# Moving one weight rounding to GpSimd and half a scaling to VectorE in the head of a hybrid mixer kernel

## The chip, the cores and the metric

The kernel runs on one core of a Trainium2 chip. The metric is the device time in microseconds of one execution; less is better. The engines are TensorE (PE: matrix products and transposes, into PSUM), VectorE (DVE), ScalarE (ACT), GpSimd (POOL) and SyncE (SP, which here only issues loads and stores). Each has its own instruction queue, worked off in order; semaphores join them.

## The reference

One layer: `x + rmsnorm_post(mixer(rmsnorm_pre(x)))`, with x of 512 tokens by 2048 channels, float32. What matters here is the input norm and the projection:

```python
h = rmsnorm(x, pre_norm_g[l])                     # 512 x 2048
proj = jnp.einsum('btd,dn->btn', h, w_in[l])      # 2048 -> 7168 columns
q, fz, iv, gate_a, u, ug, gate_b = jnp.split(proj, split_pts, axis=-1)
o_a = hgrn2_mixer(q, fz, iv, lower_bounds[l], hg_norm_g[l]) * silu(gate_a)
o_b = conformer_conv(u, ug, dw_kernel[l], ...) * silu(gate_b)
y = concatenate([o_a, o_b]) @ w_out[l]
x = x + rmsnorm(y, post_norm_g[l])
```

## The kernel before, in words

Products are done in split precision. Every operand is split into a rounded part ("hi", type fp32r) and the remainder ("lo", the value minus hi), and hi·hi + hi·lo + lo·hi are added in PSUM. Weights come in units of 1024 rows by 128 columns (a tile of 128 x 1024 in `w_raw`, ring of four slots). For each unit ScalarE writes the rounded `w_hi` (`hi_unit`, line 661) and counts `hi_done`; GpSimd subtracts it to get `w_lo` (`lo_unit`, line 527) and counts `lo_done`.

The program text of an engine is its order of work. The head, which is the only part that the change touches, goes as follows.

- SyncE loads x's tiles 0 and 1 (128 tokens each, in halves), then the units 0, 2 and 1 (`FIRST = (0, 2, 1, 3)`), then x's tiles 2 and 3, unit 3, and small parameters. Later loads into a ring slot wait on `lo_done`.
- For a tile of x the sum of squares is taken (tiles 0, 1 and 3 on ScalarE, with a part of tile 1 on VectorE; tile 2 on VectorE, line 1124), ScalarE makes the reciprocal root (`x_root`), and the tile is scaled in two halves of 1024: tiles 0 to 2 on VectorE (line 1095, semaphore `x_scaled`), tile 3 on ScalarE (line 731, `x_scaled3`).
- TensorE first runs 20 warming products (`keep_warm`, line 1616), then transposes tile 0's channel blocks 0 to 11 (line 1629), runs 5 more warming products, and transposes the same blocks of tile 1. Tiles 0 and 1 are the first half of the tokens, 2 and 3 the second.
- From each transposed block (128 channels x 256 tokens in PSUM) ScalarE writes `h_hi` (line 696) and VectorE `h_lo` (line 1099). There are 16 blocks for each half.
- TensorE multiplies (line 1647, `half_products`). Part 0 is w_hi·h_hi, part 1 w_hi·h_lo, part 2 w_lo·h_hi. First units 0 and 2 in part 0, blocks 0 to 3 and 4 to 7 in turn; then the transposes of blocks 12 to 15; part 1 of both; part 2 of both; then unit 1 with its three parts; unit 3's parts 0 and 1; the transposes of tiles 2 and 3, blocks 0 to 11; unit 3's part 2; and then all four units for the second half.

ScalarE's order in the head is: sums of tiles 0 and 1, unit 0, h_hi blocks 0 to 3, unit 2, h_hi 4 to 11, unit 1, h_hi 12 to 15, the sum of tile 3, two roots, unit 3, tile 3's two scalings, h_hi of the second half. VectorE's is: scalings of tiles 0 and 1, h_lo 0 to 11, tile 2's sum, h_lo 12 to 15, tile 2's two scalings, h_lo of the second half.

Of the kernel before, what the change touches and what calls it, by code (L numbers as in the profile page):

```python
# [27 lines left out]
def build_layer(nc, x, pre_norm_g, post_norm_g, w_in, lb_logits, hg_norm_g, dw_kernel, dw_bias,  # L28
                conv_ln_g, conv_ln_b, w_out, out):
    fp32, fp32r, i8 = mybir.dt.float32, mybir.dt.float32r, mybir.dt.int8  # L30
    ALU, ACT, AX = mybir.AluOpType, mybir.ActivationFunctionType, mybir.AxisListType
    ds = bass.ds
    P = 128
    _, T, D = x.shape
    W_A = lb_logits.shape[1]
    W_B = dw_bias.shape[1]
# [4 lines left out]
    HK = KT // 2  # L41
    TT = T // P
    UW = HK * P
    RING = 4
# [3 lines left out]
    WARM = 20  # L48
    FIRST = (0, 2, 1, 3)
# [7 lines left out]
    for j in range(1, J):  # L57
        conv = [(name, j, half) for name in ("UG", "U") for half in range(2)]
        vals_now = [("V",) + step for step in V_STEPS[4 * (j - 1):4 * j]]
        first, then = (vals_now, conv) if j == 1 else (conv, vals_now)  # L60
# [119 lines left out]
    with ctx:  # L180
        def sb(name, shape, dt=fp32):
            return ctx.enter_context(nc.sbuf_tensor(name, shape, dt))

        def sems(names):
            return [ctx.enter_context(nc.semaphore(n)) for n in names.split()]
# [4 lines left out]
        w_raw = sb("w_raw", [P, RING * UW])  # L190
        w_hi = sb("w_hi", [P, RING * UW], fp32r)
        w_lo = sb("w_lo", [P, RING * UW], fp32r)
        mix = sb("mix", [P, KT * T])
# [52 lines left out]
        rst = sb("rst", [P, 2 * TT])  # L246
# [9 lines left out]
        def x_pair(th, k):  # L256

            return bank(2 + (k // 2) % 6)[:, (k % 2) * 2 * P:(k % 2 + 1) * 2 * P]

        def h_pair(h, th, k):  # L260

            return h[:, (th * KT + k) * 2 * P:(th * KT + k + 1) * 2 * P]
# [4 lines left out]
        (gain_in, par_in, res_in, stored) = sems("gain_in par_in res_in stored")  # L267
        x_in = sems("x_in0a x_in0b x_in1a x_in1b x_in2 x_in3")
        raw_in = sems("raw_in0 raw_in1 raw_in2 raw_in3")
        (hi_done, lo_done, unit_done) = sems("hi_done lo_done unit_done")  # L270
        (pool_c, ident_ready, masks_ready, par_t, par_ready, lb_v, lb_s) = sems(
            "pool_c ident_ready masks_ready par_t par_ready lb_v lb_s")
        (gain_t, gain_col, eps_ready, x_ss, x_rst, x_scaled, x_tr, x_hi, x_lo, x_sq, x_ln) = sems(
# [83 lines left out]
        def x_tr_count(th, k):  # L357

            return k // 4 + 1 if th == 0 else KT // 4 + k // 4 + 1
# [146 lines left out]
        def _(pool):  # L506
            g = nc.gpsimd
# [14 lines left out]
            def lo_unit(n, s, r):  # L522

                if not (isinstance(n, int) and n < RING):
                    pool.wait_ge(hi_done, n + 1)
                a = slice(s * UW, (s + 1) * UW)
                g.tensor_tensor(w_lo[:, a], w_raw[:, r * UW:(r + 1) * UW], w_hi[:, a].bitcast(fp32), ALU.subtract).then_inc(lo_done, 1)  # L527
# [64 lines left out]
                            w_in[0, 2 * P * block:2 * P * (block + 1), ds(col, 512)].rearrange("(k p) c -> p k c", p=P),  # L592
                            accum_op=ALU.add).then_inc(v_added[u], 16)

            for at, n in enumerate(FIRST):
                pool.wait_ge(hi_done, at + 1)
                lo_unit(n, n, n)
            for u in range(HU - 1):
                v_add_weights("P5", u)
# [38 lines left out]
            for u in range(HU):  # L638
                q = RAW["P7", u]
# [9 lines left out]
        def _(act):  # L649
            A = nc.scalar.activation  # L650

            def hi_unit(n, slot, q, first=False, squares=None, raw=None):

                raw = slot if raw is None else raw
                act.wait_ge(raw_in[raw], 16 * (q + 1))
                if squares is not None:
                    act.wait_ge(norm_done, squares)
                if not first:
                    act.wait_ge(unit_done, n - RING + 1)
                a = slice(slot * UW, (slot + 1) * UW)  # L660
                A(w_hi[:, a], w_raw[:, raw * UW:(raw + 1) * UW], ACT.Copy).then_inc(hi_done, 1)  # L661

            def softplus_of_abs(src, tmp, sem, base):

# [10 lines left out]
            def x_root(tt, sums):  # L675

                act.wait_ge(x_ss, sums)
                A(rst[:, tt:tt + 1], ssq[:, tt:tt + 1], ACT.Ln, scale=1.0 / D, bias=EPSB).then_inc(x_ln, 1)
                act.wait_ge(x_ln, tt + 1)
                A(rst[:, tt:tt + 1], rst[:, tt:tt + 1], ACT.Exp, scale=-0.5).then_inc(x_rst, 1)  # L680
# [12 lines left out]
            def x_hi_part(th, k):  # L693

                act.wait_ge(x_tr, x_tr_count(th, k))
                A(h_pair(h_hi, th, k), x_pair(th, k), ACT.Copy, scale=gcol[:, k:k + 1]).then_inc(x_hi, 1)
# [14 lines left out]
            x_stats_halves(0)  # L711
            x_stats_shared(1)
            hi_unit(0, 0, 0, first=True)
            act.wait_ge(gain_col, 1)
            for k in range(4):
                x_hi_part(0, k)
            hi_unit(2, 2, 0, first=True)
            for k in range(4, 12):
                x_hi_part(0, k)
            hi_unit(1, 1, 0, first=True)  # L720
            for k in range(12, KT):
                x_hi_part(0, k)
# [1 line left out]
            A(gates[:, D:2 * D], mix[:, 3 * D:4 * D], ACT.Square, accum_out=ssq[:, 3:4]).then_inc(x_ss, 1)  # L724
            x_root(2, 3)
            x_root(3, 3)
            hi_unit(3, 3, 0, first=True)
            act.wait_ge(x_rst, 4)
            for half in range(2):
                a = mix[:, 3 * D + half * UW:3 * D + (half + 1) * UW]  # L730
                A(a, a, ACT.Copy, scale=rst[:, 3:4]).then_inc(x_scaled3, 1)
            for k in range(KT):
                x_hi_part(1, k)

# [238 lines left out]
            squares = [0]  # L973
# [106 lines left out]
        def _(dve):  # L1080
# [6 lines left out]
            def x_scale(tt):  # L1087
                for half in range(2):
                    x_scale_half(tt, half)

            def x_scale_half(tt, half):

                dve.wait_ge(x_rst, tt + 1)
                a = mix[:, tt * D + half * UW:tt * D + (half + 1) * UW]
                V.tensor_scalar(a, a, rst[:, tt:tt + 1], None, ALU.mult).then_inc(x_scaled, 1)

            def x_lo_part(th, k):
                dve.wait_ge(x_hi, KT * th + 2 * (k // 2) + 2)
                V.scalar_tensor_tensor(h_pair(h_lo, th, k), x_pair(th, k), gcol[:, k:k + 1], h_pair(h_hi, th, k).bitcast(fp32),
                                       ALU.mult, ALU.subtract).then_inc(x_lo, 1)  # L1100
# [25 lines left out]
            for k in range(12, KT):  # L1126
                x_lo_part(0, k)
            x_scale(2)
            for k in range(KT):
                x_lo_part(1, k)  # L1130

# [455 lines left out]
            for tt in range(TT):  # L1587
                a = slice(TT + tt, TT + tt + 1)
                V.tensor_reduce(rst[:, a], ssq[:, tt * CHUNKS + 1:(tt + 1) * CHUNKS], AX.X, ALU.add).then_inc(y_ssum, 1)
            dve.wait_ge(y_ssum, TT)  # L1590
            for tt in range(TT):
                a = slice(TT + tt, TT + tt + 1)
# [15 lines left out]
        def _(pe):  # L1608
# [4 lines left out]
            def keep_warm(n):  # L1613

                for _ in range(n):
                    mm(OB[:, 3 * P:], ident[:, :], ident[:, :], start=True, stop=True)  # L1616
# [5 lines left out]
            def x_transposes(th, tt, k0, k1, mark):  # L1622

                for k in range(k0, k1):
                    if k % HK == 0 and tt == 3:
                        pe.wait_ge(x_scaled3, k // HK + 1)
                    elif k % HK == 0:
                        pe.wait_ge(x_scaled, 2 * tt + k // HK + 1)
                    ins = nc.tensor.transpose(x_pair(th, k)[:, (tt % 2) * P:(tt % 2 + 1) * P],
                                              mix[:, tt * D + k * P:tt * D + (k + 1) * P], ident[:, :])  # L1630
                    if mark and k % 4 == 3:
                        ins.then_inc(x_tr, 1)

            def half_products(n, th, part, k0, k1):

                b, half = n // 2, n % 2
                v = slice(th * T // 2, (th + 1) * T // 2)
                for k in range(k0, k1):
                    kt = half * HK + k
                    w = (w_lo if part == 2 else w_hi)[:, n * UW + k * P:n * UW + (k + 1) * P]  # L1640
                    h = h_pair(h_lo if part == 1 else h_hi, th, kt)
                    if n < 2:
                        if part == 0:
                            pe.wait_ge(x_hi, KT * th + kt + 1)
                        if part == 1:
                            pe.wait_ge(x_lo, KT * th + kt + 1)
                    ins = mm(bank(b)[:, v], w, h, start=part == 0 and kt == 0, stop=part == 2 and kt == KT - 1)  # L1647
                return ins

            pe.wait_ge(gain_col, 1)  # L1650
            x_transposes(0, 0, 0, 12, False)
            keep_warm(WARM // 4)
            x_transposes(0, 1, 0, 12, True)


            for k in (0, 4):
                for n in (0, 2):
                    pe.wait_ge(hi_done, FIRST.index(n) + 1)
                    half_products(n, 0, 0, k, k + 4)
            pe.wait_ge(x_lo, 4)  # L1660
            x_transposes(0, 0, 12, KT, False)
# [5 lines left out]
                pe.wait_ge(lo_done, FIRST.index(n) + 1)  # L1667
                half_products(n, 0, 2, 0, HK)
            for n in (1, 3):
                pe.wait_ge(hi_done, FIRST.index(n) + 1)  # L1670
                half_products(n, 0, 0, 0, HK)
                half_products(n, 0, 1, 0, HK)
                if n == 3:
                    for k0 in range(0, 12, 4):
                        x_transposes(1, 2, k0, k0 + 4, False)
                        x_transposes(1, 3, k0, k0 + 4, True)
                pe.wait_ge(lo_done, FIRST.index(n) + 1)
                half_products(n, 0, 2, 0, HK)
# [62 lines left out]
            for n in range(RING, N_HEAD):  # L1741
# [3 lines left out]
                name, j, half = UNITS[n]  # L1745
# [106 lines left out]
            for s in range(OUT_U):  # L1852
                n = N_OUT + s
# [58 lines left out]
```

## Time and profile before

| | |
|---|---|
| median of 3 runs | 859.86 us (859.55 to 860.05) |
| the profiled execution | 859.81 us |
| its span (first to last instruction) | 858.1 us |
| TensorE busy | 845.8 us (99%) |
| VectorE busy | 644.8 us (75%) |
| ScalarE busy | 446.9 us (52%) |
| GpSimd busy | 402.7 us (47%) |
| mean granted clock of TensorE | 0.997 |

The span is what the trace holds; 1.7 us of the execution lie around it. A busy time is the sum of the instructions' times, without the instructions that issue DMAs or wait.

### The profile page before, as it was taken

The page shows a single profiled execution, that of the slowest core. Times are in us where ns is not written, and L with a number is a line of the kernel's source. Part 1 is how long each engine was busy: PE and PEld are TensorE (multiplying, and loading weights), DVE is VectorE, ACT ScalarE, POOL GpSimd, SP SyncE. Part 2 cuts the span into 40 slices and gives each one's busy share as a digit, 9 for nine tenths or more (in the row PEclk, how much of TensorE's full clock was granted, in tenths as well). Part 3 has the DMA queues.
Part 4 walks back from the last instruction along what each step waited for, and adds up shares of the span by engine and source line. Part 5 has one row for each costly group of instructions (what it writes and reads, how often), then busy time and mean ns, then how long its engine had stood idle before and what let it go on. Part 6 is the DMA issues. An engine that isn't in the chain of part 4 may idle for free.

```text
span 858.1 us, 12144 instructions
## 1 busy us (share of the span) xinstructions
PE 845.8 (99%) x4162; PEld 709.7 (83%) x4162; DVE 644.8 (75%) x1033; ACT 446.9 (52%) x692; POOL 402.7 (47%) x209
## 2 busy tenths in 40 slices
PE   8999999999999999999999999999999999999996
PEld 7978888888888888888888888888888888888885
DVE  4668789998989994957758496684947893787557
ACT  7854444453432366646646564574656842554442
POOL 3588778799746345242533425244243444032000
PEclk9999999999999999999999999999999999999998
DMA  9999976879405224141331324223231256888945
GB/s 309 249 208 250 241 148 159 201 168 209 123 26 147 83 65 123 51 122 50 98 98 49 98 66 118 60 80 91 63 108 49 79 165 198 223 146 171 268 198 196
DMA packets 127135, 119.15 MB, mean 139 GB/s; under 512 B 3408, under 2 KB 102009, under 8 KB 124537
## 3 DMA queue, kind: packets, MB, share of 16 engines
q1 hardware_dynamic: 117289, 88.24, 33.7%
q0 software_dynamic: 9056, 25.17, 15.9%
q10 hardware_dynamic: 752, 5.25, 1.6%
q8 instruction: 22, 0.36, 0.2%
q14 instruction: 16, 0.13, 0.0%
HBM read 103.96 MB, written 4.19 MB: 126 GB/s over the span
## 4 chain that ended last, share of the span: by engine, by line
PE 96%; ACT 1%; DVE 1%; POOL 1%; issue 0%; DVEq 0%; POOLq 0%; ACTq 0%
PE banks L1704 19%; PE banks L1706 19%; PE banks L1705 19%; PE banks L1737 6%; PE banks L1738 6%; PE banks L1736 6%; PE banks L1849 3%; PE banks L1848 3%; PE banks L1847 3%; PE banks L1647 2%; PE banks L1768 1%; PE banks L1758 1%; PE banks L1616 1%; PE banks L1774 1%; PE banks L1802 1%; PE banks L1777 1%
## 5 line engine op out<-in xcount | busy, mean ns | idle before, releaser
L527 POOL TENSOR_TENSOR w_lo<-w_raw,w_hi 128x1024 fp32r<-128x1024 f32 x122 | 309.6, 2547 | 320.1 <-ACT w_hi L661 300.0
L1704 PE MATMUL banks<-h_hi,w_hi 128*128 128x512 f32 x736 | 291.2, 396 | 0.7 <-POOL w_lo L527 0.7
L1706 PE MATMUL banks<-h_hi,w_lo 128*128 128x512 f32 x736 | 286.7, 390 | 0.0
L1705 PE MATMUL banks<-h_lo,w_hi 128*128 128x512 f32 x736 | 286.5, 389 | 0.0
L1166 DVE SCALAR_TENSOR_TENSOR banks<-work,tap,banks 128x512 f32<-128x512 f32 x238 | 179.8, 755 | 7.9
L1704 PEld LDWEIGHTS banks<-h_hi,w_hi 128*128 128x128 f32 x736 | 138.3, 188 | 29.2 <-POOL w_lo L527 1.1
L1706 PEld LDWEIGHTS banks<-h_hi,w_lo 128*128 128x128 f32 x736 | 138.1, 188 | 29.1
L1705 PEld LDWEIGHTS banks<-h_lo,w_hi 128*128 128x128 f32 x736 | 138.3, 188 | 28.1 <-issue 0.5
L661 ACT ACTIVATE w_hi<-w_raw 128x1024 fp32r<-128x1024 f32 x105 | 110.5, 1052 | 92.8 <-PE banks L1706 51.9
L1847 PE MATMUL banks<-w_hi,h_hi 128*128 128x512 f32 x128 | 50.8, 397 | 0.0
L1849 PE MATMUL banks<-w_hi,h_lo 128*128 128x512 f32 x128 | 49.9, 390 | 0.0
L1848 PE MATMUL banks<-w_lo,h_hi 128*128 128x512 f32 x128 | 49.8, 389 | 0.0
L1736 PE MATMUL banks<-w_hi,sides 128*128 128x512 f32 x128 | 49.8, 389 | 0.0
L1737 PE MATMUL banks<-w_lo,sides 128*128 128x512 f32 x128 | 49.8, 389 | 0.0
L1738 PE MATMUL banks<-w_hi,sides 128*128 128x512 f32 x128 | 49.8, 389 | 0.0
L1004 ACT ACTIVATE w_hi<-w_raw 128x1024 fp32r<-128x1024 f32 x24 | 25.1, 1056 | 34.5 <-PE banks L1849 21.1
L1517 DVE TENSOR_TENSOR w_lo<-w_raw,w_hi 128x1024 fp32r<-128x1024 f32 x22 | 26.8, 1223 | 20.2 <-ACT w_hi L1004 20.2
L557 POOL TENSOR_TENSOR w_lo<-gates,w_hi 128x1024 fp32r<-128x1024 f32 x12 | 31.5, 2624 | 12.6 <-ACT w_hi L758 12.6
L1736 PE MATMUL banks<-w_hi,h_hi 128*128 128x512 f32 x96 | 37.4, 389 | 0.0
L1737 PE MATMUL banks<-w_lo,h_hi 128*128 128x512 f32 x96 | 37.4, 389 | 0.0
L1738 PE MATMUL banks<-w_hi,h_lo 128*128 128x512 f32 x96 | 37.3, 389 | 0.0
L1397 DVE COPY_PREDICATED work<-mask,banks 128x192 f32<-128x192 int8 (+2 forms) x48 | 14.6, 304 | 27.6 <-PE banks L1768 20.2
(232 smaller groups left out, 1305.0 us busy)
## 6 DMA issues: line engine op xcount, KB each, us to landing
w_raw<-in_w_in SPq DMA_DIRECT2D x112, 512.0 KB, 3.8
w_raw<-in_w_out SPq DMA_DIRECT2D x32, 512.0 KB, 5.0
gates<-in_w_in POOLq DMA_DIRECT2D x12, 512.0 KB, 7.7
work<-in_w_out POOLq DMA_DIRECT2D x12, 512.0 KB, 10.2
work<-h_hi POOLq DMA_DIRECT2D x4, 1024.0 KB, 9.8
work<-h_lo POOLq DMA_DIRECT2D x4, 1024.0 KB, 10.3
mix<-in_x ACTq DMA_DIRECT2D x4, 1024.0 KB, 9.9
out_y<-mix SPq DMA_DIRECT2D x3, 1024.0 KB, 3.9
```

Source lines behind the costliest of these rows:

```text
L527: g.tensor_tensor(w_lo[:, a], w_raw[:, r * UW:(r + 1) * UW], w_hi[:, a].bitcast(fp32), ALU.subtract).then_inc(lo_done, 1)
L661: A(w_hi[:, a], w_raw[:, raw * UW:(raw + 1) * UW], ACT.Copy).then_inc(hi_done, 1)
L1166: V.scalar_tensor_tensor(dst, src, tp[:, w:w + 1], acc, ALU.mult, ALU.add).then_inc(tap_done, 1)
L1704: mm(o, wh, hh, start=kt == 0, stop=False)
L1705: mm(o, wh, hl, start=False, stop=False)
L1706: ins = mm(o, wl, hh, start=False, stop=kt == KT - 1)
L1736: mm(bank(b + n), ah, w_hi[:, w], start=first, stop=False)
L1737: mm(bank(b + n), ah, w_lo[:, w], start=False, stop=False)
L1738: ins = mm(bank(b + n), al, w_hi[:, w], start=False, stop=last)
L1847: mm(o, ah, w_hi[:, w], start=first and k == 0, stop=False)
L1848: mm(o, ah, w_lo[:, w], start=False, stop=False)
L1849: ins = mm(o, al, w_hi[:, w], start=False, stop=last and k == 1)
```

## The change

Four things are done in the head, and the semaphores are fitted to them.

- Unit 2 (the second of `FIRST`) is rounded by GpSimd, with a `tensor_copy` ahead of its subtracts, as soon as the unit has landed. It counts a new semaphore, `second_hi`. ScalarE no longer rounds it; to keep the count of `hi_done`, ScalarE waits for `second_hi` before unit 3 and then adds 2.
- ScalarE thus writes h_hi blocks 0 to 11 in one row.
- Tile 3's second half is scaled by VectorE, behind tile 2's two halves; ScalarE scales the first half only.
- The 5 warming products between the transposes of tile 0 and those of tile 1 are gone.

```diff
-            for at, n in enumerate(FIRST):
-                pool.wait_ge(hi_done, at + 1)
+            n = FIRST[1]
+            pool.wait_ge(raw_in[n], 16)
+            g.tensor_copy(w_hi[:, n * UW:(n + 1) * UW], w_raw[:, n * UW:(n + 1) * UW]).then_inc(second_hi, 1)
+            for n, ready, done in zip(FIRST, (hi_done, second_hi, hi_done, hi_done), (1, 1, 2, RING)):
+                pool.wait_ge(ready, done)
                 lo_unit(n, n, n)
...
-            for k in range(4):
-                x_hi_part(0, k)
-            hi_unit(2, 2, 0, first=True)
-            for k in range(4, 12):
+            for k in range(12):
                 x_hi_part(0, k)
             hi_unit(1, 1, 0, first=True)
...
-            hi_unit(3, 3, 0, first=True)
+            act.wait_ge(second_hi, 1)
+            hi_unit(3, 3, 0, first=True, units=2)
             act.wait_ge(x_rst, 4)
-            for half in range(2):
-                a = mix[:, 3 * D + half * UW:3 * D + (half + 1) * UW]
-                A(a, a, ACT.Copy, scale=rst[:, 3:4]).then_inc(x_scaled3, 1)
+            a = mix[:, 3 * D:3 * D + UW]
+            A(a, a, ACT.Copy, scale=rst[:, 3:4]).then_inc(x_scaled3, 1)
...
             x_scale(2)
+            x_scale_half(3, 1)
...
-                    if k % HK == 0 and tt == 3:
-                        pe.wait_ge(x_scaled3, k // HK + 1)
+                    if k == 0 and tt == 3:
+                        pe.wait_ge(x_scaled3, 1)
                     elif k % HK == 0:
-                        pe.wait_ge(x_scaled, 2 * tt + k // HK + 1)
+                        pe.wait_ge(x_scaled, 2 * tt + k // HK + (0 if tt == 3 else 1))
...
             x_transposes(0, 0, 0, 12, False)
-            keep_warm(WARM // 4)
             x_transposes(0, 1, 0, 12, True)
...
-                    pe.wait_ge(hi_done, FIRST.index(n) + 1)
+                    pe.wait_ge(second_hi if n == FIRST[1] else hi_done, 1)
                     half_products(n, 0, 0, k, k + 4)
...
-                pe.wait_ge(hi_done, FIRST.index(n) + 1)
+                pe.wait_ge(hi_done, 2 if n == FIRST[2] else RING)
```

## Rows read from the trace of the kernel before

**Rows 1.** The page, busy time of TensorE, its share and instructions.

```profile
PE 845.8 (99%) x4162; PEld 709.7 (83%) x4162; DVE 644.8 (75%) x1033; ACT 446.9 (52%) x692; POOL 402.7 (47%) x209
```

**Rows 2.** The chain that ended last, 8 to 60 us: start, us, what.

```profile
12.08 1.12 PE banks L1616 x10
...
15.30 0.95 ACT w_hi L661
...
16.30 2.32 PE banks L1647 x12
```

**Rows 3.** Timeline of ScalarE, 8 to 31 us: start, us, instruction.

```profile
13.73 1.57 ACT L696 ACTIVATE h_hi<-banks,work 128x256 fp32r<-128x256 f32 x4 [1.17 <-PE banks L1629]
...
16.12 3.04 ACT L696 ACTIVATE h_hi<-banks,work 128x256 fp32r<-128x256 f32 x8
...
21.34 2.03 ACT L724 ACTIVATE gates<-mix 128x2048 f32<-128x2048 f32 x1
...
24.35 1.04 ACT L661 ACTIVATE w_hi<-w_raw 128x1024 fp32r<-128x1024 f32 x1
25.30 2.17 ACT L731 ACTIVATE mix<-mix,rst 128x1024 f32<-128x1024 f32 x2
```

**Rows 4.** Timeline of GpSimd, 8 to 44 us.

```profile
12.72 2.37 POOL L527 TENSOR_TENSOR w_lo<-w_raw,w_hi 128x1024 fp32r<-128x1024 f32 x1 [10.66 <-ACT w_hi L661]
...
20.19 4.52 POOL L527 TENSOR_TENSOR w_lo<-w_raw,w_hi 128x1024 fp32r<-128x1024 f32 x1 [1.47 <-ACT w_hi L661]
...
39.25 2.41 POOL L527 TENSOR_TENSOR w_lo<-w_raw,w_hi 128x1024 fp32r<-128x1024 f32 x1 [3.00 <-ACT w_hi L661]
```

**Rows 5.** Timeline of VectorE, parts of 11 to 42 us.

```profile
11.37 1.41 DVE L1095 TENSOR_SCALAR mix<-mix,rst 128x1024 f32<-128x1024 f32 x2
...
17.01 3.22 DVE L1099 SCALAR_TENSOR_TENSOR h_lo<-banks,work,h_hi 128x256 fp32r<-128x256 f32 x8 [0.74 <-ACT h_hi L696]
20.15 2.28 DVE L1124 CUSTOM_DVE_ANT_0 gates<-mix 128x2048 f32<-128x2048 f32 x1
...
39.90 1.79 DVE L1141 TENSOR_TENSOR lbw<-lbw 128x8 f32<-128x8 f32 x1
```

**Rows 6.** Timeline of TensorE, parts of 18 to 57 us.

```profile
25.08 1.12 PE L1647 MATMUL banks<-h_hi,w_lo 128*128 128x256 f32 x8
...
27.96 2.78 PE L1629 MATMUL banks<-ident,mix 128*128 128x128 f32 x24
30.50 1.19 PE L1647 MATMUL banks<-h_hi,w_lo 128*128 128x256 f32 x8
...
56.27 0.50 PE L1704 MATMUL banks<-h_hi,w_hi 128*128 128x512 f32 x1 [0.73 <-POOL w_lo L527]
```

**Rows 7.** Two issues of SyncE, then the DMA view: size, us to landing.

```profile
3.47 1.91 SPq L403 DMA_DIRECT2D w_raw<-in_w_in  x1
w_raw<-in_w_in SPq DMA_DIRECT2D x1, 512.0 KB, 9.8
...
11.24 0.43 SPq L447 DMA_DIRECT2D mix<-in_x  x1
mix<-in_x SPq DMA_DIRECT2D x1, 1024.0 KB, 8.9
```

**Rows 8.** GpSimd's groups by form: busy us, mean ns.

```profile
L609 POOL MEMSET work<- 128x512 f32 x1 | 0.5, 514 | 0.0
...
L516 POOL MEMSET ones<- 128x128 f32 x1 | 0.2, 204 | 0.3 <-POOLq L1901 0.3
```

**Rows 9.** Busy time by stage: PE, PEld, DVE, ACT, POOL, granted clock, DMA.

```profile
9.00:10.20 1.20, 0.06 (x1) 0.03 (x1) 1.07 (x4) 1.20 (x3) 0.00 (x0) 1.00 1.10 329
...
14.50:16.30 1.80, 1.24 (x5) 0.57 (x4) 1.66 (x4) 1.80 (x5) 0.58 (x1) 1.00 0.99 414
...
850.00:851.00 1.00, 0.13 (x1) 0.00 (x0) 0.45 (x2) 0.81 (x3) 0.00 (x0) 1.00 0.00 0
...
853.00:854.00 1.00, 0.00 (x0) 0.00 (x0) 1.00 (x3) 0.00 (x0) 0.00 (x0) 0.70 0.91 367
```

More of the change, by code:

```diff
@@ L269, in build_layer @@
         raw_in = sems("raw_in0 raw_in1 raw_in2 raw_in3")
-        (hi_done, lo_done, unit_done) = sems("hi_done lo_done unit_done")
+        (hi_done, lo_done, unit_done, second_hi) = sems("hi_done lo_done unit_done second_hi")
         (pool_c, ident_ready, masks_ready, par_t, par_ready, lb_v, lb_s) = sems(
@@ L650, in _, with hi_unit @@
             A = nc.scalar.activation
-            def hi_unit(n, slot, q, first=False, squares=None, raw=None):
+            def hi_unit(n, slot, q, first=False, squares=None, raw=None, units=1):
                 raw = slot if raw is None else raw
@@ L660, in hi_unit @@
                 a = slice(slot * UW, (slot + 1) * UW)
-                A(w_hi[:, a], w_raw[:, raw * UW:(raw + 1) * UW], ACT.Copy).then_inc(hi_done, 1)
+                A(w_hi[:, a], w_raw[:, raw * UW:(raw + 1) * UW], ACT.Copy).then_inc(hi_done, units)
             def softplus_of_abs(src, tmp, sem, base):
```

## The prediction

> **What bounds the kernel now.** I read the page first, then the chain of waits that ended last, then the timelines of the five engines over the first 60 us, then the DMA issues and the granted clock. TensorE is busy for 99% of the span [rows 1]. So the kernel is TensorE's stream with a few holes; an edit pays only if it closes a hole, takes work out of the stream, or opens a new hole. Nothing behind 60 us is touched, and TensorE waits only once between 30 and 60 us, 0.73 us ahead of 56.27 [rows 6], at the end of a chain that starts from the second half's transposes and so moves with them. What TensorE has gained by its transposes of tiles 2 and 3 (27.96 us [rows 6]) is therefore the gain of the kernel.
>
> In the head the chain is: five warming products, 12.08 to 13.20; tile 1's transposes; ScalarE's rounding of h, four pieces from 13.73 [rows 3]; ScalarE's rounding of the second unit's weights (unit 2), 15.30 to 16.25, for which TensorE waits until 16.30; products; and from there TensorE without a hole [rows 2].
>
> **Part 1, the warming products.** Tile 1's first half is scaled by the first of the two pieces that begin at 11.37; two take 1.41 with a small overlap, so it is ready at about 12.12 and the other half at 12.78 [rows 5]. The transposes start at 12.15 in place of 13.20, and their ninth comes at about 13.0, behind the second half. Gain 1.05 us. ScalarE's piece 0 of h moves from 13.73 to 12.68, just behind unit 0's rounding, whose remainder GpSimd began at 12.72 [rows 4].
>
> **Part 2, unit 2 off ScalarE.** The chain's 0.95 us goes [rows 2]: twelve pieces follow one another, 1.57 + 3.04 us, to 17.3 in place of 19.1 or so [rows 3]. TensorE would be 1.05 + 0.95 = 2.0 us early: unit 1's third part (its lo products) would be wanted at 25.08 - 2.0 = 23.1 [rows 6].
>
> **What GpSimd's copy costs.** The weights of unit 2 land at 3.47 + 9.8 = 13.27 us [rows 7]. No GpSimd copy is in the trace. From below: a memset that writes 512 elements takes 0.51 and one of 128 takes 0.20 [rows 8], 0.81 ns an element, hence 0.93 us for 1024. From above: its subtract, which reads two operands, takes 2.37 [rows 4]. A copy reads one operand; I take 1.1, near the writer and near ScalarE's 1.04 for the same rounding [rows 3], since a second operand is what a copy lacks. It is ready at 14.4, while TensorE finishes unit 0's first four products at about 14.4: hidden. If it cost 2.4, TensorE would wait until 15.7 and be some 0.6 us later there.
>
> **What is queued behind it.** GpSimd now does copy, lo of unit 0, lo of unit 2, lo of unit 1, lo of unit 3, in one queue. Before, lo of unit 0 began at 12.72 [rows 4]; now it begins at 14.4. And VectorE's sum of squares of tile 2 (line 1124, two operands from SBUF, 2.28 us) stands in the same place. Before, it began at 20.15 and GpSimd's subtract, begun at 20.19, took 4.52 and ended 2.28 after VectorE's end [rows 4, 5]: they exclude each other. The other way round, VectorE's product of 8 columns took 1.79 us from 39.90, ending as GpSimd's subtract of 39.25 to 41.66 ended [rows 4, 5]. The eight pieces of line 1099 from 17.01, which read PSUM and one SBUF operand, kept 0.40 each beside a subtract: no conflict [rows 5].
>
> The Trainium skill, SBUF — State Buffer, section Who interferes with whom, has this as an exclusive lock on a port pair, held for a whole instruction, the second to issue being blocked. The rows agree (4.52 against 2.37); by it the sum is the one below.
>
> So with GpSimd continuously busy from 13.27: copy 1.1 and a hand-over of 0.05 (ScalarE's end 16.25 to TensorE 16.30 [rows 2]) to 14.42; two subtracts of 2.37 to 19.16. VectorE's twelve lo pieces end at about 18.4 (two rounded pieces at 13.5, then 12 x 0.40); its sum then waits for lo of unit 2, runs 19.16 to 21.44, and lo of unit 1 follows, 2.37, to 23.81. TensorE gets it at 23.86 where it wanted it at 23.1: a new wait of 0.8 us. Net 25.08 - 23.86 = 1.2 us early.
>
> In between: lo of unit 0 (16.8) and of unit 2 (19.2) precede their uses (19.2 and 20.2). VectorE's last four pieces of the first half run 21.4 to 23.1, in step with TensorE's use of them (22.6 to 23.1).
>
> The Trainium skill, GPSIMD Engine Reference, section 3 Performance versus the Vector engine, puts one-operand bodies at 1.03 cycles an element; as an estimate that is 0.88 us for 1024, and by it the gain would be 1.4 us. No row of this trace has such a copy.
>
> **Part 3, half of tile 3's scaling.** Tile 3 of x lands at 11.24 + 8.9 = 20.1 [rows 7], so ScalarE's sum over it moves only from 21.34 to 20.15, and unit 3's rounding ends at 24.2 in place of 25.4 [rows 3]. Its new wait for the copy (14.4) costs nothing. ScalarE scales the first half to 25.3; VectorE scales tile 2 and the second half of tile 3: free at 23.1, blocked by lo of unit 1 until 23.8, three pieces of 0.7 [rows 5] to 26.0. TensorE wants tile 2 at 27.96 - 1.2 = 26.8 and tile 3's second half at about 28. Before, both halves were ready at 27.5, 0.5 us ahead of 27.96. So this part gains nothing by itself; it costs nothing while VectorE ends before 28; without it ScalarE would end at 26.4, still in time. Lo of unit 3, blocked until 26.0, ends at 28.4; TensorE wants it at 30.50 - 1.2 = 29.3 [rows 6].
>
> SP's queue: its load for slot 0 waits for lo of unit 0, now at 16.8 in place of 15.1, but it stands behind SP's parameter loads, which end later than that; the next waits for lo of unit 1 and moves 0.9 earlier. No cost.
>
> **Sum.** -1.05 - 0.95 + 0.8 = -1.2 us. The profiled execution has 859.81 us with span 858.10; the median of the runs is 859.86. I forecast 858.6.
>
> **Rivals.**
> (A) *The sum of squares is starved.* GpSimd's next subtract is already queued when lo of unit 2 ends; it may take the port first. Then lo of unit 1 runs 19.2 to 21.5, the sum 21.5 to 23.8, the last four lo pieces 23.8 to 25.4, and TensorE's second part of unit 1 ends at 25.6 in place of 25.08: +0.5 us, 860.3. For it: nothing on GpSimd stands between the two subtracts, both inputs are ready. Against: VectorE asks 0.8 us sooner. It becomes slower by 0.2% with a copy of over 2.3 us beside it: 861.6. 0.15.
> (B) *The copy costs as much as a subtract.* GpSimd's row moves back by 1.3: 25.1, hence +0.1 us, 859.9. For it: no copy was measured here; against: one operand. 0.13.
> (C) *VectorE breaks into a running subtract.* Lo of unit 2 ends at 21.5, TensorE stalls 1.1 us there, lo of unit 1 at 23.8 no longer limits (24.4): -0.7, 859.1. VectorE's wait from 39.90 to 41.69 speaks against it [rows 5]. 0.07.
> (D) *The clock falls.* Without the warming products TensorE is thinly used from 13.4 to 16.4. At 1.2 GHz some 4 us of stream would take 2 to 4 us more: 861 to 863. Against: granted clock stayed 1.00 (2.4 GHz) with a hole of 1.14 us in 9.00 to 10.20, and at 1.24 busy of 1.80 in 14.50 to 16.30; it fell only in 853 to 854, after work had ended at 850.1 [rows 9]. 0.05.
> (E) *GpSimd isn't limiting* because the copy is quick and the later hole at 56.27 closes too: up to 2.0 us, 857.8. GpSimd's serial work puts the copy's part at 1.4 us at most, so the rest must come from that hole. 0.07.
> The main case: 0.53, own range 858.4 to 858.9.
>
> **How the numbers follow.** A measurement tells about 0.2% (1.7 us) from no change. Faster: E and a remainder, 0.08. Slower: D and the worse end of A, 0.09. Within: 0.83. The range 858.1 to 860.4 takes in the main case, A, B and C, and leaves out D, most of E and A's far end.
>
> **What would show it.** Tile 1's transposes at 12.15; unit 2's copy on GpSimd from 13.3 to 14.4; the sum of squares long or late, and lo of unit 1 ending near 23.8; TensorE idle 0.8 us for it; tiles 2 and 3 transposed at 26.8; clock 1.00. I'd be wrong if lo of unit 1 isn't what TensorE waits for, if the copy is far from 1.1 us, or if the 1.2 us at 27.96 doesn't arrive at 60 us.

## The result and the profile after

| | before | after |
|---|---|---|
| median of 20 runs each | 859.38 us (859.09 to 860.32) | 858.23 us (857.97 to 858.98) |
| profiled execution, span | 858.1 us | 856.8 us |
| TensorE busy | 845.8 us | 845.0 us |

The ratio is 0.9984 with a 95% interval of 0.9978 to 0.9990: 1.15 us faster, small but clear of no change. The lines after are those of the file after: 1616 and 1629 are now 1617 and 1630, 1647 is 1648, ScalarE's 661 and 696 are 664 and 699; in the variants below they shift by one or two more.

TensorE's timeline of the changed kernel, from the transposes of tile 0 on:

```profile
10.59 1.06 PE L1630 MATMUL banks<-ident,mix 128*128 128x128 f32 x8 [1.15 <-DVE mix L1095]
11.80 2.28 PE L1630 MATMUL banks<-ident,mix 128*128 128x128 f32 x16 [0.16 <-DVE mix L1095]
13.93 3.33 PE L1648 MATMUL banks<-h_hi,w_hi 128*128 128x256 f32 x16
17.09 1.03 PE L1630 MATMUL banks<-ident,mix 128*128 128x128 f32 x8
...
23.72 1.12 PE L1648 MATMUL banks<-h_hi,w_lo 128*128 128x256 f32 x8
...
26.60 2.78 PE L1630 MATMUL banks<-ident,mix 128*128 128x128 f32 x24
...
54.91 0.50 PE L1704 MATMUL banks<-h_hi,w_hi 128*128 128x512 f32 x1 [0.72 <-POOL w_lo L527]
```

Unit 1's third part starts at 23.72 in place of 25.08, the transposes of tiles 2 and 3 at 26.60 in place of 27.96, and the product behind the one later hole at 54.91 in place of 56.27 [rows 6]: three times 1.36 us. The hole ahead of it keeps its length (0.72 against 0.73). So the whole gain is made ahead of 23.72, and nothing is lost behind it; the span moves by 1.3.

ScalarE, VectorE and GpSimd in the same stretch, three timelines:

```profile
13.31 4.50 ACT L699 ACTIVATE h_hi<-banks,work 128x256 fp32r<-128x256 f32 x12 [0.65 <-PE banks L1630]
17.60 1.15 ACT L664 ACTIVATE w_hi<-w_raw 128x1024 fp32r<-128x1024 f32 x1
18.55 1.66 ACT L699 ACTIVATE h_hi<-banks,work 128x256 fp32r<-128x256 f32 x4
20.00 2.01 ACT L724 ACTIVATE gates<-mix 128x2048 f32<-128x2048 f32 x1
```

```profile
9.47 0.17 DVE L1105 COPY work<-banks 128x16 f32<-128x16 f32 x1 [7.33 <-PE banks L1621]
...
14.18 4.80 DVE L1099 SCALAR_TENSOR_TENSOR h_lo<-banks,work,h_hi 128x256 fp32r<-128x256 f32 x12 [1.02 <-ACT h_hi L699]
18.89 2.30 DVE L1124 CUSTOM_DVE_ANT_0 gates<-mix 128x2048 f32<-128x2048 f32 x1
...
22.70 4.79 DVE L1095 TENSOR_SCALAR mix<-mix,rst 128x1024 f32<-128x1024 f32 x3
```

```profile
13.28 1.04 POOL L597 CAST w_hi<-w_raw 128x1024 fp32r<-128x1024 f32 x1 [11.22 <-DMA w_raw<-in_w_in]
14.29 9.17 POOL L527 TENSOR_TENSOR w_lo<-w_raw,w_hi 128x1024 fp32r<-128x1024 f32 x3
24.11 2.82 POOL L527 TENSOR_TENSOR w_lo<-w_raw,w_hi 128x1024 fp32r<-128x1024 f32 x1 [0.65 <-ACT w_hi L664]
```

Three things are to be seen. ScalarE's twelve pieces follow at 0.36 us each, with no weight rounding between. The copy takes 1.04 us. And GpSimd's three subtracts end at 14.29 + 9.17 = 23.46, 0.26 before TensorE comes to the third part of unit 1: it was not waited for here.

This execution began late. The gain column was copied at 9.47; before, that was at 9.09 (the chain of the kernel before has 9.09 0.18 DVE work L1105). The difference lies in the first 20 warming products (two instructions each in the trace): both rows start at 1.70, and they took 7.58 us after and 7.19 before. They run at 6 to 7 instructions a us at first and at some 11 later, and the step comes at about 7 us before, nearly 8 after (between 7 and 8 us there are 11 and 8), and a little behind 5 in experiment 6. The granted clock reads 1.00 throughout, so no row shows what makes the step. Counted from the gain column to unit 1's third part, TensorE's stream was 15.99 us before and is 14.25 after, 1.74 us shorter.

### The profile page after: what moved, and what is told of

Same layout as the page of the kernel before. It is cut to its first block, busy times and chain, and to the rows that moved or that the text cites. A ratio compares the mean times of both kernels' runs of the same rounds, so it can differ in the third digit from the quotient of the medians.

```text
span 856.8 us, 12125 instructions
## 1 busy us (share of the span) xinstructions
PE 845.0 (99%) x4152; PEld 708.8 (83%) x4152; DVE 646.7 (75%) x1034; ACT 445.2 (52%) x690; POOL 403.9 (47%) x210
## 4 chain that ended last, share of the span: by engine, by line
PE 96%; DVE 1%; POOL 1%; ACT 1%; issue 0%; DVEq 0%; POOLq 0%; ACTq 0%
PE banks L1704 19%; PE banks L1706 19%; PE banks L1705 19%; PE banks L1736 6%; PE banks L1737 6%; PE banks L1738 6%; PE banks L1847 3%; PE banks L1848 3%; PE banks L1849 3%; PE banks L1648 2%; PE banks L1768 1%; PE banks L1758 1%; PE banks L1774 1%; PE banks L1617 1%; PE banks L1802 1%; PE banks L1777 1%
## 5 line engine op out<-in xcount | busy, mean ns | idle before, releaser
L1398 DVE COPY_PREDICATED work<-mask,banks 128x192 f32<-128x192 int8 (+2 forms) x48 | 14.5, 303 | 27.5 <-PE banks L1768 20.2
```

## The experiments

Each was timed beside the kernel before, which had medians of 859.52 us (experiments 1, 3, 4 and 5, one chip) and 859.57 us (2, 6, 7 and 8, another chip). The changed kernel's median of 858.23 us was measured apart from both.

**1. The warming products alone (no_warm).**

```diff
             x_transposes(0, 0, 0, 12, False)
-            keep_warm(WARM // 4)
             x_transposes(0, 1, 0, 12, True)
```

> The kernel before without the five warming products, nothing else. Theory 1 (the parts add up along TensorE's stream): 0.8 us faster than before, since the first h_hi piece comes 0.8 us sooner after the gain column. Theory 2 (the order in which VectorE's sum of squares of tile 2 and GpSimd's subtract of unit 1 meet decides): in the kernel before they start at 20.15 and 20.19, a tie; both move together here, so where the sum wins 0.8 us faster, where the subtract wins the sum ends 2.3 us later, the last four h_lo pieces with it, and the gain is lost (about 0.5 us slower than a run in which the sum wins before).

Measured 858.80 us, ratio 0.9992 (0.9983 to 1.0001): inconclusive as a median, but the runs fall apart: eight from 858.4 to 859.4 and three from 860.4 to 860.6. TensorE's mean granted clock over the execution was 0.995 in exactly these three, and 0.997 or 0.998 in the eight. The profiled one is of the three (860.38), and busy time by stage shows where the clock fell:

```profile
14.50:16.30 1.80, 1.24 (x7) 0.87 (x7) 1.06 (x3) 1.80 (x5) 1.30 (x2) 1.00 1.03 430
16.30:17.90 1.60, 1.60 (x7) 1.33 (x7) 1.60 (x5) 1.60 (x6) 1.40 (x1) 0.63 1.01 425
...
19.50:20.00 0.50, 0.50 (x4) 0.50 (x3) 0.50 (x1) 0.07 (x1) 0.50 (x1) 0.50 1.16 291
20.00:20.50 0.50, 0.50 (x6) 0.50 (x6) 0.50 (x1) 0.50 (x2) 0.50 (x1) 0.87 1.36 312
```

The granted clock (third number from the end) falls from 1.00 to 0.50, that is from 2.4 to 1.2 GHz, between 16.3 and 17 us, and is back shortly after 20. TensorE's timeline has the price:

```profile
17.99 1.91 PE L1629 MATMUL banks<-ident,mix 128*128 128x128 f32 x8
```

Eight transposes take 1.91 us where the changed kernel's took 1.03. It is rival D of the prediction, in a kernel that has only this part of the change. What tipped the clock is open: from 9.00 to 16.30 TensorE was busy for 5.49 us here and for 5.44 in the profile of the kernel before, where the clock stayed at 1.00, and both had 1.24 of 1.80 in 14.50 to 16.30. The kernel before had one such run itself (860.90 us, mean clock 0.995, of 33). The sum of squares started ahead of the subtract in this profile too (19.15 and 19.18), so theory 2's bad order did not come up.

**2. Three warming products in the hole (no_warm_fill).**

```diff
                     half_products(n, 0, 0, k, k + 4)
+                    if (k, n) == (0, 0):
+                        for _ in range(3):
+                            mm(bank(1)[:, 3 * P:], ident[:, :], ident[:, :], start=True, stop=True)
```

> As no_warm, with three warming products put into TensorE's hole ahead of unit 2's first products (14.6 to 15.3), where they delay nothing. Theory 1 (in no_warm the granted clock fell to 0.50 because TensorE was thinly used from 12.7 to 16.8, and that makes its slow runs of 860.4 to 860.6): the clock stays 1.00, the runs above 860 are gone, median 858.5 to 858.7. Theory 2 (those runs come from the landing times of the loads): the same spread as no_warm, a quarter of the runs above 860.

Measured 858.99 us (858.43 to 859.29), ratio 0.9992 (0.9983 to 1.0001). The median is above what was expected, but none of eleven runs is above 859.3, and the clock is 1.00 in every stage of its profile, 14.5 to 16.3 too, where TensorE was busy 1.80 of 1.80. The mean clock is 0.997 or 0.998 in all eleven. With experiment 1's three runs at 0.995, the clock is what sets no_warm's runs above 860 apart. That the three products prevent them is likely, not proved: it is none of eleven against three of eleven, and on another chip, though the clock fell on that chip too (experiment 7).

**3. The rounding alone (copy_only).** The changed kernel with the warming products and both scalings on ScalarE put back.

> Only the rounding of unit 2 goes to GpSimd; warming products stay, ScalarE scales both halves of tile 3. Theory 1: 0.95 us faster, ScalarE's piece of the chain. Theory 2: unit 1 is rounded by about 19.1 and the subtract of unit 1 starts before VectorE's sum (19.3); the sum waits until 21.5, the last h_lo pieces end at 25.4, and TensorE stands at the second part of unit 1: 0.3 us slower than before, or no change.

Measured 858.48 us, ratio 0.9988 (0.9979 to 0.9997): 1.04 us faster, with an interval of 0.3 to 1.8 us. In its profile it is 15.05 us from the gain column (8.61) to unit 1's third part (23.66), 0.94 less than before. Theory 2 falls. The sum started at 18.84, as the subtract of unit 2 ended, and came ahead of the subtract of unit 1, whose input had been ready since 18.7.

**4. Half the scaling alone (half_only)**, and **5. the change without it (after_no_half).**

```diff
-            a = mix[:, 3 * D:3 * D + UW]
-            A(a, a, ACT.Copy, scale=rst[:, 3:4]).then_inc(x_scaled3, 1)
+            for half in range(2):
+                a = mix[:, 3 * D + half * UW:3 * D + (half + 1) * UW]
+                A(a, a, ACT.Copy, scale=rst[:, 3:4]).then_inc(x_scaled3, 1)
```

> Only the second half of tile 3 is scaled by VectorE. Both theories: within 0.1 us of before, as both halves are ready before TensorE has come to them either way; slower by up to 0.3 us if VectorE, blocked by the subtract of unit 3, ends after 28 us.

> The changed kernel, but ScalarE scales both halves of tile 3 as before. Both theories: the same time as the changed kernel within 0.1 us (1.15 us faster than before): ScalarE would end the scaling at 26.1, before TensorE's transposes at 26.6. If half the scaling on VectorE had been needed, 0.3 us or more of the gain is missing here.

Measured 859.30 us, ratio 0.9997 (0.9988 to 1.0006), and 858.24 us, ratio 0.9985 (0.9976 to 0.9994) where the changed kernel has 0.9984. Neither shows an effect of this part; an effect below some 0.8 us would lie within the intervals, but TensorE has no hole at the transposes of tiles 2 and 3 in either profile. On the same chip, after_no_half is only 0.24 us faster than copy_only, from which it differs by the warming products alone. The intervals overlap, so the two medians do not show this by themselves. The profiles show where part of the 0.8 us stays. TensorE's timeline of after_no_half, then GpSimd's and VectorE's:

```profile
22.16 1.12 PE L1648 MATMUL banks<-h_lo,w_hi 128*128 128x256 f32 x8
23.27 1.21 PE L1648 MATMUL banks<-h_hi,w_lo 128*128 128x256 f32 x8
```

```profile
14.03 9.19 POOL L527 TENSOR_TENSOR w_lo<-w_raw,w_hi 128x1024 fp32r<-128x1024 f32 x3
```

```profile
8.79 0.17 DVE L1106 COPY work<-banks 128x16 f32<-128x16 f32 x1 [6.64 <-PE banks L1621]
...
18.30 2.63 DVE L1125 CUSTOM_DVE_ANT_0 gates<-mix 128x2048 f32<-128x2048 f32 x1
```

This execution began 0.68 us sooner than that of the changed kernel. The subtracts end at 23.22, and the third part of unit 1 starts at 23.27, 1.11 us after the second where eight products take 0.96: the wait that was predicted is there, 0.15 us long. Against copy_only, the first h_hi piece came 0.72 us sooner behind the gain column (3.92 in place of 4.64); the wait took 0.15, the eight products behind it 0.09 (1.05 in place of 0.96), and the gain column was 0.18 later. TensorE began the transposes of tiles 2 and 3 at 26.24 in place of 26.55. VectorE's sum took 2.63 in place of 2.28, since it asked while a subtract ran, and then came first.

**6. A second copy ahead of GpSimd's queue (copy_twice).**

```diff
             pool.wait_ge(raw_in[n], 16)
+            g.tensor_copy(w_lo[:, 3 * UW:4 * UW], w_raw[:, n * UW:(n + 1) * UW])
```

> The changed kernel with a second, useless copy of 1.04 us ahead of GpSimd's queue. Theory 1 (GpSimd's queue is the next bound of the head, 0.3 us or less behind TensorE): lo of unit 1 ends near 24.5 in place of 23.5, TensorE stands 0.8 to 1.3 us at unit 1's third part, and the time is 0.8 to 1.2 us over that of the changed kernel, about that of before. Theory 2 (TensorE's own stream is the bound with room to spare): no change against the changed kernel.

Measured 859.04 us, ratio 0.9995 (0.9986 to 1.0004). That is 0.8 us over the changed kernel's median, or 0.6 us if each is taken against its own kernel before (0.53 faster and 1.15), for 1.0 us of work on an engine that is busy 47% of the span. Theory 1 holds. VectorE's timeline, then TensorE's:

```profile
18.05 3.95 DVE L1125 CUSTOM_DVE_ANT_0 gates<-mix 128x2048 f32<-128x2048 f32 x1
```

```profile
22.35 1.67 PE L1649 MATMUL banks<-h_lo,w_hi 128*128 128x256 f32 x8
24.29 1.21 PE L1649 MATMUL banks<-h_hi,w_lo 128*128 128x256 f32 x8 [0.28 <-POOL w_lo L527]
```

The third part of unit 1 starts 1.94 us after the second, where 0.96 would do: TensorE lost 0.98 us. The wait for `w_lo` is only the end of that. The second part was itself stretched from 1.12 to 1.67, since VectorE's last h_lo pieces came late (from 21.93), behind a sum that had waited for the subtract of unit 2. GpSimd's queue thus holds TensorE up in two ways, and the later one, lo of unit 1, sets 24.29.

**7. The other order of sum and subtract (sum_last).**

```diff
             dve.wait_ge(x_in[4], 16)
+            dve.wait_ge(lo_done, 3)
```

> The changed kernel, but VectorE's sum of squares of tile 2 waits for GpSimd's subtract of unit 1 (the order of rival A, forced). Rival A's working: the subtract runs 19.0 to 21.3, the sum 21.3 to 23.6, the last four h_lo pieces to 25.3, TensorE ends unit 1's second part at 25.5: 0.5 us slower than before, 1.7 us slower than the changed kernel. If the order did not matter, the time of the changed kernel.

Measured 860.59 us, ratio 1.0017 (1.0008 to 1.0027): 1.0 us slower than before, 2.4 over the changed kernel's median. The ten runs are of two kinds: four from 861.5 to 861.8 with a mean granted clock of 0.995, and six from 860.0 to 860.7 with 0.996 or 0.997. The six have a median of 860.46, 0.9 us slower than before, so by the times rival A's price of 0.5 was too low, and on top of it the clock falls here in four of ten runs. The profiled run was the quickest of the ten (860.02). In it VectorE's last h_lo pieces hold TensorE up:

```profile
23.82 1.56 PE L1649 MATMUL banks<-h_lo,w_hi 128*128 128x256 f32 x4 [0.80 <-DVE h_lo L1099]
```

In this profile the third part of unit 1 starts at 25.23, only 0.15 later than before (25.08), less than rival A's 0.5; what the other five of the six have beside it, no profile shows.

**8. An earlier start (early).** VectorE scales tile 0's first half before it copies the gain column, tile 0's transposes don't wait for the column, and `WARM` is 17.

```diff
-            dve.wait_ge(gain_t, 1)
-            V.tensor_copy(gcol, bank(0)[:, 0:KT]).then_inc(gain_col, 1)
-            dve.wait_ge(gain_col, 1)
             x_scale_half(0, 0)
+            dve.wait_ge(gain_t, 1)
+            V.tensor_copy(gcol, bank(0)[:, 0:KT]).then_inc(gain_col, 1)
```

> The changed kernel, but VectorE scales tile 0's first half before it copies the gain column, TensorE's transposes of tile 0 don't wait for that column, and 17 warming products stand ahead of it in place of 20. The first transposes come 0.4 to 0.7 us sooner. Theory 1 (GpSimd's queue, tied to the landing of unit 2 at 13.0 to 13.3, is the next bound): lo of unit 1 still ends at 23.2 to 23.5, a wait for it of 0.3 to 0.7 us appears, and no more than 0.3 us is gained over the changed kernel. Theory 2 (TensorE's stream is the bound): 0.4 to 0.7 us gained.

Measured 858.15 us, ratio 0.9984 (0.9975 to 0.9993), not shown to be better than the changed kernel. TensorE's, VectorE's and GpSimd's timelines:

```profile
9.08 1.09 PE L1629 MATMUL banks<-ident,mix 128*128 128x128 f32 x8 [1.73 <-DVE mix L1095]
...
21.87 1.29 PE L1647 MATMUL banks<-h_lo,w_hi 128*128 128x256 f32 x8
23.45 1.22 PE L1647 MATMUL banks<-h_hi,w_lo 128*128 128x256 f32 x8 [0.29 <-POOL w_lo L527]
```

```profile
18.02 3.11 DVE L1123 CUSTOM_DVE_ANT_0 gates<-mix 128x2048 f32<-128x2048 f32 x1
```

```profile
13.22 1.04 POOL L597 CAST w_hi<-w_raw 128x1024 fp32r<-128x1024 f32 x1 [11.16 <-DMA w_raw<-in_w_in]
14.23 9.16 POOL L527 TENSOR_TENSOR w_lo<-w_raw,w_hi 128x1024 fp32r<-128x1024 f32 x3
```

The first transposes come 1.5 us sooner than in the changed kernel's profile (0.4 to 0.7 was expected), the second part of unit 1 0.89 sooner, the third part only 0.27: GpSimd's queue, which starts with the landing of unit 2, ends at 23.39 all the same. From the second part's start to the third's it is 1.58 us where 0.96 would do, so TensorE lost 0.62 us, in the same two ways as in experiment 6.

## Why the prediction was wrong

The forecast of 858.6 us, 1.2 faster, was met by 1.15, inside the range. (In absolute time it was met less well, by 858.23: the forecast started from 859.86, and the kernel before has a median of 859.38 over 20 runs.) It is wrong in what it made of that: it put 0.83 on a change that can't be told from none and 0.08 on faster. The step behind this, that a measurement tells about 0.2% (1.7 us) from no change, was taken without a row that gives it; the three runs before lay within 0.50 us of each other. Twenty runs of each kernel tell 0.16% from none (0.9978 to 0.9990), so the likeliest case's own 1.2 us was a gain, and the chances should have leaned that way.

The sum, too, is right partly by luck. By its own sign ("wrong if lo of unit 1 isn't what TensorE waits for") it failed in the changed kernel's profile. By steps:

- **Part 1, 1.05 us: 0.8.** From the gain column to the first h_hi piece it was 13.73 - 9.09 = 4.64 us, and is 13.31 - 9.47 = 3.84; it is 3.84 in experiments 1 and 2 as well. The prediction let tile 1's transposes start at 13.20 before, where the chain sets the end of the last warming product. TensorE's timeline has them overlap it, from 13.04 (row below). That is 0.16 of the 0.25 missing. The rest is small: the start came 3.08 us behind the column in place of 3.06 (12.55 - 9.47 against 12.15 - 9.09), and the first piece 0.76 behind the start, where it had been 0.69.

```profile
13.04 1.47 PE L1629 MATMUL banks<-ident,mix 128*128 128x128 f32 x12
```

- **Part 2, 0.95 us: right.** The stream is 1.74 shorter in all, so 0.94 is left for this part, and copy_only's profile has 0.94 for it alone.
- **The copy, 1.1 us: 1.04.** Between its bounds 0.93 and 2.37. The Trainium skill, GPSIMD Engine Reference, section 3, gives one-operand bodies 1.03 cycles an element, by estimate 0.88 us; the row of 1.04 decides.
- **GpSimd's queue and the wait of 0.8 us: the term that was mis-sized.** The mechanism is there (experiments 5, 6 and 8), but lo of unit 1 ended at 23.46 in place of 23.81 (0.13 by the copy and its hand-over, 0.22 by what follows, 9.17 in place of 9.39), and TensorE came at 23.72 in place of 23.1. TensorE lost nothing to it in the changed kernel's profile, 0.15 in that of an earlier start (experiment 5) and 0.62 in `early`. The sum holds three errors that nearly cancel: 0.25 too much gain for part 1, 0.8 charged for a wait that did not come, and no term for the late start of 0.38. So 1.36 stands where 1.2 was forecast (1.2 - 0.25 + 0.8 - 0.38 = 1.37).
- **The start of the head** was taken as fixed. It varies with the warming products: the gain column is copied from 8.21 to 9.47 in the nine profiles with 20 of them ahead of it.
- **Part 3, nothing: no effect seen** (experiments 4 and 5). VectorE ended at 27.5, not 26.0, since the subtract of unit 3 (24.11 to 26.93) came between its scalings; TensorE's need was later still.
- **Rival A** has the right mechanism if the order is forced (experiment 7), but the order never came of itself in a profile: VectorE went ahead of a subtract that was ready, after a wait in experiments 5, 6 and 8, and as the subtract before it ended in the changed kernel and experiment 3. The Trainium skill, SBUF — State Buffer, section Who interferes with whom, has the second to issue blocked by a lock; 2.63, 3.95 and 3.11 us in place of 2.28 agree.
- **Rival D**, the clock, did not come up in the changed kernel (clock 1.00 through the head; no run of 20 above 859.0 or with a mean clock below 0.997) but did in no_warm. With the rounding moved TensorE is busy from 14.5 to 16.3 for 1.80 of 1.80, with 10 products and transposes, in place of 1.24 with 7 in no_warm. That this protects the changed kernel is not shown: the kernel before has the 1.24 too and kept its clock in its profile, and experiment 7, whose profile (of a run that kept the clock) has 1.80, lost it in four runs of ten.
- **Rivals B and C** are out by the rows of the copy and of the whole-instruction waits. Of **rival E** one half came true in the profile, that GpSimd did not limit; the other half, a closed hole at 54.91, did not.

## What to carry to other kernels

An engine of low busy share can be the next bound in a short stretch: read its queue from the landing that starts it, and compare its end with the time at which the bounding engine will come after the edit. Parts of a change that shorten the same stream stop adding up once such a queue is near: as TensorE came sooner, what it lost to the queue grew from 0 to 0.15 and 0.62 us. And state a small gain as a gain when enough runs will be made to see it.

## What the runs showed of the hardware

- VectorE's two-operand sum and GpSimd's subtract excluded each other in every profile, as their lengths tell. A sum that asked during a subtract took 2.63 to 3.95 us in place of 2.28 and then went ahead of the next subtract.
- GpSimd's rounding copy of 128 x 1024 took 1.04 us, its subtract on the same size 2.36 from start to start.
- The granted clock fell to 0.50 in no_warm without a long idle stretch: TensorE had 2.75 us of work in 9.00 to 13.00, 1.50 in 13.00 to 14.50 and 1.24 in 14.50 to 16.30. It cost 0.88 us over eight transposes; the three runs above 860 are some 2 us over the quickest ones. The mean clock of an execution shows such a fall without a profile: 0.995 in the three runs of experiment 1, in four of experiment 7 and in one of the kernel before, and in no other run.
- The first 20 warming products do not take the same time in each execution: 6.31 to 7.58 us from 1.70 in nine profiles, with a step in their rate that came between 5 and 8 us in the three compared, while the granted clock reads 1.00. The head starts behind them; how much of the spread between runs this makes is not shown.
